# Decay factors made on the chip from one row of rates, in a one-core layer kernel

### What does this kernel compute?

```python
t = jnp.linspace(0.0, 1.0, L, dtype=f32)
h = jnp.sin(freq * (z @ f1_w.astype(f32) + f1_b.astype(f32)))
h = jnp.sin(freq * (h @ f2_w.astype(f32) + f2_b.astype(f32)))
h = h @ f3_w.astype(f32)
...
deltas = jnp.abs(jnp.linspace(min_decay, max_decay, HY_WIDTH, dtype=f32))
decay = jnp.exp(-t[:, None] * deltas[None, :])
h_fwd = h[:, :HY_WIDTH] * decay
h_bwd = h[:, HY_WIDTH:] * decay
```

### Which lines change?

The host no longer passes the decay window. It passes one row: 1024 rates and 128 ones, and in three further columns of `f_vec` the negative time of each token. ScalarE's queue loads the row into one partition. Two matmuls with the 128 ones as weights spread the rates over the partitions of two PSUM banks, and six exponentials, scaled by a token's negative time, write the window to where the load put it. They stand ahead of ScalarE's first sine. The first sum of squares, which stood there, moves behind that sine, to the other two. VectorE's wait for the load becomes a wait for the second sine.

```diff
-        fv = view(RE, 11776, 3)
+        fv = view(RE, 11776, 6)
+        rates = RA[0:1, 0:HYW + P]
...
-            sp.dma_start(dec[:, 0, :], decay[0]).then_inc(dec_in, 16)
-            sp.dma_start(dec[:, 1:3, :], decay[1:3].rearrange("m p d -> p m d")).then_inc(dec_in, 16)
...
             mm(bank(0, T), f1[0:HE, :], zf[0:HE, :], start=True, stop=True).then_inc(f_mm, 1)
+            pe.wait_ge(rates_in, 16)
+            for n in range(2):
+                mm(bank(4 + n), rates[:, HYW:HYW + P], rates[:, n * NC_:(n + 1) * NC_], start=True, stop=True)\
+                    .then_inc(f_mm, 1)
             pe.wait_ge(f_sin, 1)
...
             act.dma_start(KC[:, N_COLS:N_COLS + N_TABS], tabs).then_inc(small_in, 16)
+            act.dma_start(rates, decay).then_inc(rates_in, 16)
...
-            act.wait_ge(x_in, 16)
-            squares(0)
+            for n in range(2):
+                act.wait_ge(f_mm, 2 + n)
+                for m in range(MT):
+                    A(dec[:, m, n * NC_:(n + 1) * NC_], bank(4 + n), ACT.Exp, scale=fv[:, 3 + m:4 + m])
             act.wait_ge(f_arg, 1)
             A(arg, arg, ACT.Sin).then_inc(f_sin, 1)
-            for m in range(1, MT):
-                act.wait_ge(xs_in[m - 1], 16)
+            for m in range(MT):
+                if m:
+                    act.wait_ge(xs_in[m - 1], 16)
+                else:
+                    act.wait_ge(x_in, 16)
                 squares(m)
...
-            sine_argument(6, fv[:, 2:3], 2)
+            sine_argument(6, fv[:, 2:3], 4)
...
-            dve.wait_ge(dec_in, 32)
+            dve.wait_ge(f_sin, 2)
             filter_taps(0, 4)
```

More of the change, by code:

```diff
@@ L268, in build @@
         piece_used, gu_done, down_done = sem("piece_used"), sem("gu_done"), sem("down_done")
-        small_in, x_in, filt_in, f3_in, dec_in, dft_in, inv_in, qk_in, cache_in, xres_in, wr_in = (
-            sem(n) for n in ("small_in", "x_in", "filt_in", "f3_in", "dec_in", "dft_in", "inv_in", "qk_in",
+        small_in, x_in, filt_in, f3_in, rates_in, dft_in, inv_in, qk_in, cache_in, xres_in, wr_in = (
+            sem(n) for n in ("small_in", "x_in", "filt_in", "f3_in", "rates_in", "dft_in", "inv_in", "qk_in",
                              "cache_in", "xres_in", "wr_in"))
@@ L3525, in positions @@
         z = np.concatenate([t[:, None], np.cos(ang), -np.sin(ang)], axis=-1).astype(f32)
[L3526 to L3531, removed]
+        return z, t
+    zc, tc = positions(TC)
+    zl, tl = (v[np.concatenate([2 * p, 2 * p + 1])] for v in positions(TL))
     zfeat = np.ascontiguousarray(np.concatenate([zc, zl]).T)
-    decay = np.concatenate([dc, dl]).reshape(MT, P, HYW)
+    times = np.ascontiguousarray(-np.concatenate([tc, tl]).reshape(MT, P).T)
+    lo, hi = math.log(1e-2) / 1.5, math.log(1e-2) / 0.3
+    decay = np.concatenate([np.abs(np.linspace(lo, hi, HYW, dtype=f32)), np.ones(P, f32)]).reshape(1, HYW + P)
     half = HD // 2
@@ L3543, in tables @@
     rope = np.ascontiguousarray(rope.transpose(1, 0, 2, 3)).astype(f32)
-    return tabs, dft_all, zfeat, decay, rope
+    return tabs, dft_all, zfeat, times, decay, rope
 def quarter_tiles(w):
@@ L3595 @@
     f3_w = np.concatenate([a["hy_f3_w"][0][:, :HYW], a["hy_f3_w"][0][:, HYW:]])
-    tabs, dft, zfeat, decay, rope = tables()
+    tabs, dft, zfeat, times, decay, rope = tables()
+    f_vec = np.concatenate([f_vec, times], axis=1)
     router = np.zeros((P, KT, 32), np.float32)
```

### Where does the old version spend its time?

One profiled execution on the slowest core, in us unless ns is written; L12 is line 12 of the kernel. 1 busy time (PEld: TensorE's weight loads), 2 busy tenths in 40 slices (PEclk: granted clock), 3 DMA queues, 4 the chain that ended last, 5 costly groups with the idle time before them and its releaser, 6 DMA issues.

```text
span 2279.0 us, 26837 instructions
## 1 busy us (share of the span) xinstructions
PE 2166.7 (95%) x10773; PEld 1365.8 (60%) x10773; DVE 1075.7 (47%) x1704; ACT 377.3 (17%) x953; POOL 138.4 (6%) x144
## 2 busy tenths in 40 slices
PE   6999999999999999999999999999998888889997
PEld 3389974467899999999987753332332222223223
DVE  6198998776778678667654330100011110102114
ACT  3011110012443441001001231010110000000002
POOL 0001100013111110000000001100000000000000
PEclk9999999999999999999999999999999999999999
DMA  9954553342442434544453379999999999999997
GB/s 393 427 222 194 203 204 148 152 174 99 185 176 99 170 148 162 198 166 177 184 222 153 130 294 419 408 427 428 427 427 427 427 427 428 428 428 427 428 424 307
DMA packets 54293, 647.71 MB, mean 284 GB/s; under 512 B 6150, under 2 KB 6696, under 8 KB 9128
## 3 DMA queue, kind: packets, MB, share of 16 engines
q1 hardware_dynamic: 51992, 637.66, 68.0%
q10 hardware_dynamic: 2192, 8.52, 0.9%
HBM read 642.47 MB, written 3.69 MB: 284 GB/s over the span
## 4 chain that ended last, share of the span: by engine, by line
PE 74%; DMA 20%; DVE 3%; issue 1%; DVEq 1%; ACT 0%; ACTq 0%; POOL 0%; SPq 0%; POOLq 0%
PE PS L903 28%; DMA ring<-in_w_gate_up 16%; PE PS L1592 8%; PE PS L1635 7%; PE PS L761 5%; PE PS L1386 4%; PE PS L1080 3%; PE PS L1370 2%; DMA ring<-in_w_down 2%; PE PS L1553 2%; PE PS L1067 2%; PE PS L750 1%; PE PS L1711 1%; PE PS L1676 1%; DMA ring<-in_w_ada 1%
## 5 line engine op out<-in xcount | busy, mean ns | idle before, releaser
L1592 PE MATMUL PS<-ring,RF 128*48 128x512 f32 x1584 | 365.8, 596 | 55.2 <-DMA ring<-in_w_gate_up 53.5
L2496 DVE SCALAR_TENSOR_TENSOR RG<-ring,SM,RG 128x512 f32<-128x512 f32 x450 | 329.2, 770 | 17.4 <-issue 1.3
L1592 PEld LDWEIGHTS PS<-ring,RF 128*48 128x48 f32 x1584 | 97.8, 123 | 307.2 <-issue 193.8
L903 PE MATMUL PS<-RB,ring 128*128 128x192 f32 x1376 | 233.3, 327 | 0.6 <-ACT RE L1852 0.6
L903 PEld LDWEIGHTS PS<-RB,ring 128*128 128x128 f32 x1376 | 224.9, 190 | 6.7 <-ACT RE L1852 1.9
L3391 DVE TENSOR_TENSOR RB<-RB,PS 128x512 f32<-128x512 f32 x84 | 55.8, 685 | 352.6 <-PE PS L1553 352.5
L1635 PE MATMUL PS<-ring,RF 128*48 128x512 f32 x816 | 179.1, 594 | 3.8 <-DMA ring<-in_w_down 3.8
L3396 DVE TENSOR_TENSOR RG<-RF,PS 48x512 f32<-48x512 f32 x32 | 22.1, 690 | 300.6 <-ACT RF L2153 268.8
L903 PE MATMUL PS<-RE,ring 128*128 128x192 f32 x768 | 130.1, 326 | 0.0
L1635 PEld LDWEIGHTS PS<-ring,RF 128*48 128x48 f32 x816 | 51.5, 123 | 126.4 <-issue 113.2
L761 PE MATMUL PS<-ring,RB 128*128 128x512 f32 x288 | 126.9, 593 | 0.0
(11 more groups left out here) (469 smaller groups left out, 2899.2 us busy)
## 6 DMA issues: line engine op xcount, KB each, us to landing
ring<-in_w_gate_up SPq DMA_DIRECT2D x104, 2048.0 KB, 15.1
ring<-in_w_ada SPq DMA_DIRECT2D x48, 2048.0 KB, 8.7
ring<-in_w_down SPq DMA_DIRECT2D x44, 2048.0 KB, 15.7
ring<-in_w_in SPq DMA_DIRECT2D x38, 2048.0 KB, 8.3
ring<-in_w_gate_up SPq DMA_DIRECT2D x30, 1024.0 KB, 8.7
ring<-in_w_attn_o SPq DMA_DIRECT2D x8, 2048.0 KB, 7.3
ring<-in_w_out SPq DMA_DIRECT2D x8, 2048.0 KB, 8.4
ring<-in_w_down_last SPq DMA_DIRECT2D x16, 1024.0 KB, 16.5
```

The costliest lines, as they stand in the source:

```text
L903: last = mm(bank(b, TH), w(k), x(k), start=start and k == 0, stop=k == kn - 1, skip_group_check=not start)
L1592: last = mm(bank(n, p0=64 * u, p1=64 * u + SLOTS), xeT[:, 0, kk, :] if first else x_cur[:, kk, :], homes[home_of(at, 2 * i + u)][:, k * FF ...
L2496: last = stt(out=acc[c], in0=w, scalar=cond[:, kk, c:c + 1], in1=acc[c], op0=ALU.mult, op1=ALU.add)
```

### How long did it take before?

| | |
|---|---|
| median of 3 runs | 2282.19 us (2281.8 to 2284.53) |
| the profiled execution's own time | 2280.81 us |
| its span | 2279.0 us |
| TensorE matmul busy | 2166.7 us (95%) |
| VectorE busy | 1075.7 us (47%) |
| ScalarE busy | 377.3 us (17%) |
| HBM read | 642.47 MB |
| chain that ended last | PE 74%, DMA 20%, DVE 3%, issue 1% |

### Faster or slower?

The kernel needs nearly the same time, 0.14% more.

The changed kernel takes 2285.77 us (median of 20 runs, 2283.78 to 2286.75), the kernel before 2282.16 us (20 runs, 2280.27 to 2284.53). The ratio is 1.0014, with a 95% interval of 1.0008 to 1.0019: 3.2 us slower (1.8 to 4.3). The profiled execution took 2285.93 us, its span is 2284.1 us.

The account below looks back on a forecast made before the run. The prediction took ScalarE's head chain, which releases the ring through TensorE's first use of modulation weights, as the bound: slips of 0.7 to 2.4 and 0.7 us, say 2.2, gave 2282.2 + 2.2 = 2284.4 us, between 2281.6 and 2287.2.

Parts of the forecast that it names:

- the ring's next transfer: Head: the next 2 MB for the ring, issued only at 37.35 us, once TensorE has used the first quarter of modulation weights.
- The forecast of the shift: Head: sine slip and later mean square sum to 1.4 to 3.1 us, say 2.2, by which the ring restarts later.
- The removed load is worth nothing: Head: 1.5 MB less, 3.7 us of DMA time, only empties the queue sooner, at about 34 us, before TensorE's release.
- The first sine slips by 0.7 to 2.4 us: ScalarE's head: spreading matmuls and exponentials end at 10.5 to 12.2 us, where the square sum ended at 9.8.
- The lower bound: Head: 0.95 us for each spreading matmul, as in the taps' 3.79 us for four; the upper value was 2.2.
- All three square sums behind the first sine cost 0.7 us more: ScalarE's head: 6.2 us of square sums against 5.6 us from first to second sine's input, delaying the mean square.
- The slip passes one to one to the end of the wait: After the head: the ring restarts 2.2 us later, and the weight wait ending at 107.40 us ends that much later.
- a wait of 19.85 us: TensorE's wait for modulation weights, ending at 107.40 us; the queue is full until then, and TensorE leads the chain behind it.
- Everything behind shifts by that and no more: Behind the 107.40 us wait: all work comes 2.2 us later, from 2282.2 to 2284.4 us.
- A row of rates that lands late: Head, strongest way to slower: row lands at 9 us, exponentials slip 3 us more, 2287.5 us; slower had chance 0.16.

### Why was the prediction right?

The prediction was 2284.4 us, slightly slower and within 0.2%; measured were 2285.77 us, 0.14% slower. The main cause is the one it named: ScalarE's exponentials and the moved square sum stand ahead of the second sine and the input's mean square, and so put off TensorE's first use of the modulation weights, which releases the ring's next transfer. That transfer is issued at 39.70 us in place of 37.35, and the queue of transfers behind it, full again from 42 us on, sets when TensorE's last wait for modulation weights, near 107 us, ends. A delay of that chain alone, put into the kernel before with nothing else of the change, moved the transfer to 40.03 us and cost 2.5 us (0.5 to 4.6), against the change's 3.2 us (1.8 to 4.3).

The forecast of the shift, 2.2 us, was close for the head and too small for the whole: set beside the kernel before, instruction by instruction, the two traces of the changed kernel are 2.1 and 2.4 us late at 94 us, and 5.1 and 5.2 us at the end. The forecast had no term for the difference, two later steps of 1.7 and 1.5 us in these traces; that 2.2 still lies inside the measured interval is in part luck.

Point by point:

- **The removed load is worth nothing.** Right. Leaving it out with nothing in its place gave a ratio of 1.0001 (0.9992 to 1.0010), and putting 1.5 MB back into the changed kernel gave 1.0016 against 1.0014 without. The DMA engines were empty earlier (a busy share of 0.35 in place of 0.97 at 34 to 38 us) and had to wait for the same release.
- **The first sine slips by 0.7 to 2.4 us.** Right: 1.87 us, from 11.14 to 13.01, of which 0.23 came from a first matmul that began later in that execution; in another trace of the changed kernel it was 1.64. The exponentials ended at 11.72 us, in the predicted 10.5 to 12.2. The two spreading matmuls took 1.88 us each, in the upper part of 0.95 to 2.2, though they have a single row of weights to multiply. The lower bound was a misread row: the filter's four taps in 3.79 us run as two pairs, whose halves of 64 rows start within 0.01 us of each other, so a single one takes 1.9 us too.
- **All three square sums behind the first sine cost 0.7 us more.** Nearly: the mean square slipped 2.42 us, 0.55 more than the sine. (The terms of the forecast, 6.2 less 5.6 us, make 0.6.)
- **The slip passes one to one to the end of the wait.** Right: 2.2 us were predicted, the release slipped 2.35 and the matmuls behind the wait 2.43. With the exponentials made twice the wait ended 3.6 us later again. What the prediction called a wait of 19.85 us is the time of the transfer from issue to landing; TensorE stood still for 5.2 us of it, in three pieces.
- **Everything behind shifts by that and no more.** This is the weak step: the head's delay is about two thirds of the measured 3.2 us. The medians differ by 3.6 us; 2.4 us is inside the interval, so the times alone don't prove a second cause, but the traces show two further steps. The first is TensorE's clock, 1.7 us: in both traces of the changed kernel it fell to 1.2 GHz behind the last wait for modulation weights, and 16 matmuls took 3.52 us in place of 1.92. With the load put back the clock did not fall there, the trace lost nothing at this place, and the median was no lower (2286.21 us), so what the clock adds to the measured times is open. The second is a 2 MB transfer of projection weights near 540 us, which took 8.68 us in place of 7.22 and put everything behind it 1.5 us later. In all five traces of kernels with the on-chip work a 16 KB packet of an instruction queue runs inside that transfer, which took 8.53 to 8.71 us; in all three without (the kernel before, the one without its load, the one with the delay alone) the packet came 1.0 to 1.2 us after the transfer's end, and the transfer took 7.22 to 7.70 us. In the changed kernel fifteen of its sixteen parts landed by 551.77 us, and the one that had the packet between its own at 553.05. So the change put an instruction load into a transfer that TensorE waits for. No run moves that load alone, so its part in the measured times is read from the traces and not tested.
- **A row of rates that lands late.** It didn't happen: TensorE went on to the spreading matmuls at 6.03 us without a wait for a DMA. (The forecast for it, 2282.2 with 2.2 and 3 more, makes 2287.4 us and not 2287.5.)

A thing that the change did not cost is a further table load. Sine and exponential need different tables, but the load at the start of ScalarE's program is now that for the exponential, and the sine's, 1.28 us, had been there before. The Trainium skill, "ScalarE: Activation LUTs", section "What ACT_TABLE_LOAD costs", gives about 1283 ns and a drain of about 1380 ns for every switch of tables. The trace agrees on the first and shows no drain of that length here: the exponentials ended at 11.72 us, the load ran from 11.72 to 13.00 and the sine began at 13.01.

### What carries over to other kernels?

Bytes ahead of a transfer that waited for another engine's release were worth nothing here: ask what releases the next transfer, and count the change along that chain. Work that takes a load's place belongs behind the operation that the release hangs on, as far as its readers allow; no run here tried that. An engine that is busy 17% of the time, as ScalarE here, can still be the one whose order sets the start. And when a difference is larger than the forecast, set the two traces side by side at the same instruction: the places where the lag grows name the further causes.

### What did the hardware show unexpectedly?

- The clock can fall at different places in the same work. Of eight traces, two (the kernel before, and the one with the delay alone) show no fall between 50 and 130 us, four show it between 98 and 107 us, after a wait of about 2 us, and both of the changed kernel at about 110 us, after 2.98 us. A wait of the same 2.98 us in the kernel before was followed by 2.4 GHz. A fall at 100 us cost the end nothing, since the waits behind it were shorter by it: 1.59 us in place of 0.19 and 2.98. The Trainium skill, "TensorE: Matmul & The Clock Gate", section "What's actually happening", says that the number of matmuls at the lower clock at a kernel's start varies from run to run of one kernel. Here the place of a later fall varies: two kernels that are alike up to 107.9 us differ at 100 us.
- At the head, a 512-column pass took 0.94 us (3.77 us for four) where the windows list a granted clock of 1.00; passes of this size took 0.43 us later (6.87 us for sixteen). The clock column did not show that the head ran at about half the speed. The traces' first record of the clock comes only at 22.9 to 28.9 us; in the kernel before it stands at 24.06 us, and the 128-column passes, 0.21 us apart up to 23.5 us, are 0.11 us apart from 24.7 us on.
- A single 16 KB packet of instructions can hold up a 2 MB transfer. A part of the transfer whose packets take 0.61 us each had the instruction packet (0.98 us) and a slowed one of its own (1.08 us) between them and landed 1.28 us after the other fifteen. Where in the work the packet falls depends on the program: with the change it came 5.0 us after the transfer's issue (549.37 against 544.37 us), before it 8.3 us (548.52 against 540.25).
